# Contracting the second score product over 64 rows instead of 128

**Profiler page.** The page is one execution under the profiler, slowest core; times in us unless marked ns, Lnnn a source line. Parts: engine busy times, 40 slices in busy tenths (PEclk is TensorE's granted clock), DMA queues, the critical chain, the costliest instruction groups (busy, mean ns, idle before and its releaser), DMA issues.

```text
span 2590.9 us, 41905 instructions
## 1 busy us (share of the span) xinstructions
PE 2437.1 (94%) x17212; PEld 2185.0 (84%) x17212; DVE 1362.5 (53%) x2461; ACT 784.0 (30%) x1320; POOL 1060.6 (41%) x592
## 2 busy tenths in 40 slices
PE   7999988899899999999989999888998999999999
PEld 7866678677788899999988767786777889999999
DVE  8567765545554744441074677655555547444400
ACT  3233222244333222222222332222443342222211
POOL 4322333275652334444433223322756433444443
PEclk9999999999999999999999999999998999999999
DMA  4211111100000222223321111111000002222233
GB/s 149 66 41 33 44 34 38 50 1 1 25 26 17 66 90 90 90 90 98 98 73 59 41 41 41 33 33 49 1 1 26 25 18 73 90 91 90 90 98 106
DMA packets 40076, 144.39 MB, mean 56 GB/s; under 512 B 4432, under 2 KB 4560, under 8 KB 39760
## 3 DMA queue, kind: packets, MB, share of 16 engines
q1 hardware_dynamic: 39888, 141.72, 17.1%
HBM read 139.60 MB, written 2.10 MB: 55 GB/s over the span
## 4 chain that ended last, share of the span: by engine, by line
PE 80%; DVE 13%; issue 3%; ACT 2%; POOL 1%; DMA 1%; SPq 0%; DVEq 0%; ACTq 0%; POOLq 0%
PE pb L555 60%; PE pb L833 8%; PE pb L683 3%; DVE mbuf L1267 3%; PE pb L824 3%; DVE kh L1206 2%; PE pb L744 2%; PE pb L821 1%; DVE ebuf L1251 1%; DVE proj L1189 1%; PE pb L624 1%; POOL parts L439 1%; DVE proj L1216 1%; DVE mbuf L1272 1%; ACT parts L993 0%
## 5 line engine op out<-in xcount | busy, mean ns | idle before, releaser
L439 POOL TENSOR_TENSOR parts<-raw,parts 128x1024 fp32r<-128x1024 f32 x248 | 607.1, 2448 | 1050.6 <-ACT parts L993 1050.1
L555 PE MATMUL pb<-mix,parts 128*128 128x264 f32 x5376 | 838.0, 295 | 29.0 <-POOL parts L439 19.7
L555 PE MATMUL pb<-proj_r,parts 128*128 128x264 f32 x6208 | 853.0, 285 | 1.0 <-POOL parts L439 1.0
L555 PEld LDWEIGHTS pb<-proj_r,parts 128*128 128x128 f32 x6208 | 796.9, 189 | 1.5 <-issue 1.4
L555 PEld LDWEIGHTS pb<-mix,parts 128*128 128x128 f32 x5376 | 728.9, 194 | 68.2 <-issue 44.3
L993 ACT ACTIVATE parts<-raw 128x1024 fp32r<-128x1024 f32 x248 | 262.5, 1058 | 819.4 <-PE pb L555 819.3
L833 PE MATMUL pb<-v_tok,mbuf 128*128 128x64 f32 (+3 forms) x1600 | 235.8, 285 | 3.4 <-DVE o_tok L1359 1.3
L833 PEld LDWEIGHTS pb<-v_tok,mbuf 128*128 128x128 f32 (+1 forms) x1600 | 203.9, 189 | 41.5 <-issue 16.0
L956 ACT ACTIVATE ebuf<-ebuf 128x528 f32<-128x528 f32 (+4 forms) x240 | 110.9, 464 | 322.3 <-DVE ebuf L1251 196.9
L974 ACT ACTIVATE ebuf<-pb,negmax 128x528 f32<-128x528 f32 x160 | 112.1, 700 | 314.5 <-DVE negmax L1331 314.4
L1194 DVE TENSOR_TENSOR h<-h,pb 128x528 f32<-128x528 f32 x48 | 33.7, 703 | 261.6 <-PE pb L555 261.6
(11 more groups left out here) (174 smaller groups left out, 2641.4 us busy)
## 6 DMA issues: line engine op xcount, KB each, us to landing
raw<-w_stream SPq DMA_DIRECT2D x250, 512.0 KB, 3.5
w_head<-w_heads SPq DMA_DIRECT2D x8, 512.0 KB, 4.8
h<-x_t SPq DMA_DIRECT2D x8, 264.0 KB, 6.6
out_t<-h SPq DMA_DIRECT2D x8, 256.0 KB, 4.8
con<-consts SPq DMA_DIRECT2D x1, 1652.5 KB, 10.3
par<-params SPq DMA_DIRECT2D x1, 340.0 KB, 4.7
con<-consts SPq DMA_DIRECT2D x1, 128.0 KB, 6.8
```

The lines of the kernel that those rows point to most:

```text
L439: nc.gpsimd.tensor_tensor(parts[:, n % PARTS, 1, :], w, parts[:, n % PARTS, 0, :].bitcast(FP32), ALU.subtract).then_inc(split.sem, 1)
L555: last = nc.tensor.matmul(pb[rows_, 2 * p + a, 0:HALF], lhs_t, rhs[:, a * HALF:(a + 1) * HALF], start=start, stop=stop)
```

**Timings so far.**

| | before |
|---|---|
| median of 3 runs | 2592.98 us (2585.74 to 2594.21) |
| profiled execution | 2592.98 us, span 2590.9 us |
| TensorE matmul (PE) busy | 2437.1 us, 94% of the span, 17212 instructions |
| TensorE weight load (PEld) busy | 2185.0 us, 84%, 17212 |
| VectorE / ScalarE / GpSimd busy | 53% / 30% / 41% |
| mean granted TensorE clock | 0.975 of full speed |
| chain that ended last | PE 80%, DVE 13%, issue 3%, ACT 2%, POOL 1%, DMA 1% |

**Task.**

```python
def softmax_probs(qb, k, scale):
    s = jnp.einsum('bqhd,bkhd->bhqk', qb, k).astype(jnp.float32) * scale
    return jax.nn.softmax(s, axis=-1)

# differential attention, for each block of queries
p = softmax_probs(qb, k, scale).reshape(b, DIFF_HEADS, 2, qb.shape[1], t)
amap = p[:, :, 0] - lam_full * p[:, :, 1]
o = jnp.einsum('bhqk,bkhd->bqhd', amap.astype(v.dtype), v)

# mLSTM, for each chunk of 128 tokens and each direction
s = jnp.einsum('blhd,bshd->bhls', qc, kc).astype(jnp.float32) * w_intra
num = (jnp.einsum('bhls,bshv->blhv', s, vc) + ...)
```

**Modification.** The zero half of `other` is no longer written. The second product of each score takes only the head's own 64 rows of both operands, in the differential attention and in the mLSTM. The first product, over 128 rows, stays.

```diff
                 link(nc.gpsimd.tensor_scalar(lead[across, :], moving, 1.0, None, ALU.mult))
-                if hd < 2:
-                    link(nc.gpsimd.memset(other[across, :].bitcast(FP32), 0.0))
                 nc.gpsimd.tensor_tensor(other[own, :], moving, lead[own, :].bitcast(FP32), ALU.subtract).then_inc(stacks.sem, 1)
...
                     c = c * T + j * P
-                    k_both = proj_r[:, c:c + P]
+                    own = head_rows(hd)[0]
+                    k_both, k_lead = proj_r[:, c:c + P], proj_r[own, c:c + P]
                     if hi - lo == T:
                         product(1, k_both, tile_of(proj_r, lead), True, False)
-                        product(1, k_both, tile_of(proj_r, other), False, True).then_inc(qk_ps.sem, 1)
+                        product(1, k_lead, tile_of(proj_r, other, rows_=own), False, True).then_inc(qk_ps.sem, 1)
                     else:
                         o = pb[:, 2, 0:hi - lo]
                         nc.tensor.matmul(o, k_both, tile_of(proj_r, lead, lo, hi), start=True, stop=False)
-                        nc.tensor.matmul(o, k_both, tile_of(proj_r, other, lo, hi), start=False, stop=True).then_inc(qk_ps.sem, 1)
+                        nc.tensor.matmul(o, k_lead, tile_of(proj_r, other, lo, hi, own), start=False, stop=True).then_inc(qk_ps.sem, 1)
...
                     c = c * T + i * P
+                    own = head_rows(hd)[0]
 
                     product(n % 2, proj_r[:, c:c + P], tile_of(proj_r, lead), True, False)
-                    product(n % 2, proj_r[:, c:c + P], tile_of(proj_r, other), False, True).then_inc(s_ps.sem, 1)
+                    product(n % 2, proj_r[own, c:c + P], tile_of(proj_r, other, rows_=own), False, True).then_inc(s_ps.sem, 1)
```

**Predicted.** The prediction took TensorE to be the limit, with 80% of the span's chain of waits through it. Row changes (7 us at most, likely half) less about 1 us for memsets summed to +2 us: 2595 us, range 2582 to 2614.

**Effect.** Change in run time: +1.4%.

The kernel after takes 2628.31 us (median of 4 runs, 2627.06 to 2630.75), the kernel before 2593.6 us beside it: 1.0141 times as long, 95% interval 1.0124 to 1.016. The granted TensorE clock is the same (0.974 after, 0.975 before), so the clock does not explain the difference.

The account below looks back on a forecast made before the run.

Parts of the forecast that it names:

- TensorE is the limit there, and loses what its matmuls lose: In a differential-stage step, score matmuls follow value matmuls without a gap; gains or losses reach the end almost whole.
- 64 rows are no faster than 128: Second half of each score product: same columns streamed, same counts of matmuls and loads, no gain per matmul expected.
- The price of a change of rows: Score products, 160 changes from 128 rows to 64 and 160 back: about 22 ns each, 7 us at most, likely half.
- the evidence that the prediction held against a stall: The 16-row value products, which already change rows at about 22 ns a change, were said to speak against a full drain.
- The rival: Each entry into 64 rows first lets the running matmul finish: 171 ns, 160 times, giving 2620 us; chance 0.2.
- The memsets: Eight memsets go, 4.3 us of GpSimd; no TensorE wait in the step is for the stacks; about 1 us credited.

**Why the prediction was wrong.**

The main cause of the 1.41% (2593.6 to 2628.31 us): at each change between 128 and 64 rows TensorE did not load the next weights under the running matmul. Within one set of rows the load starts 3 ns after the matmul before has started, and matmuls of 264 columns are 121 ns apart, taken from the end of one to the end of the next; from 128 rows to 64 the load starts about 70 ns before that matmul ends, and the two ends are 317 ns apart. The 160 score products pay this once on the way in, 196 ns with 264 columns and less in the narrower mLSTM products, 30.7 us in all. On the way back 64 of the 80 in the mLSTM pay about as much again (308 ns instead of 111; 12.0 us in all), and those of the differential attention 55 ns. Some 10 us of this fell into waits that were there: 5.4 us into idle time of TensorE in the mLSTM, mostly behind VectorE, and 3.9 us into a hold-up ahead of the differential value products. With the change in the differential attention alone the kernel took 2607.17 us, in the mLSTM alone 2616.04, against 2591.96 before.

- **That TensorE is the limit there, and loses what its matmuls lose, held in the differential attention.** Its step grew from 3.46 to 3.66 us; 80 steps make 16 us, and 15.2 were measured. In the mLSTM it held in part: TensorE had idle time there, mostly behind VectorE, and 5.4 us of the cost fell into it.
- **That 64 rows are no faster than 128, held.** With both differential products over 64 rows, which leaves out one term of the score, the four score matmuls of a step took 0.76 us, as with 128 rows. Their loads have a mean of 195 ns against 198.
- **The price of a change of rows failed: 22 ns by the prediction, 196 ns in the trace.** This is the term of the sum that was mis-sized, with 320 x 22 = 7 us at most for ways in and back; they came to 45.6 us before what was given back. It was read from the busy time of the value products: two 16-row matmuls cover 2 x 242 ns, less 321 for the last one leaves 163, against 141 for 128 rows. But 321 ns is the mean of the two. The second alone takes 0.27 us (start us, us; kernel before):

```profile
770.93 0.27 PE L833 MATMUL pb<-v_tok,mbuf 16*128 16x128 f32 x1
```

The first takes 372 ns, and the two start 213 ns apart. Nor does that distance hold the price, as the rows don't change between them. The entry lies ahead of the first, and there the trace of the kernel before has 302 ns end to end in the differential attention where neighbours of the same rows have 112, and 321 ns on the way back to 128 rows where they have 121. So the evidence that the prediction held against a stall was itself a stall of 190 and 200 ns, hidden because busy time counts the whole record of a held-up matmul as work.

- **The rival was the right mechanism.** The prediction named a change that lets the running matmul finish, 171 ns 160 times and 2620 us, and gave it 0.2. Measured are 196 ns with 264 columns, and exits from the mLSTM products on top. Its distance of 147 ns averaged in the way back from 16 rows; with the 121 ns of neighbours on the same rows, 318 less 121 gives 197. The Trainium skill, "TensorEngine Tiling (Array Packing)", Key Properties, says that a change of tiling mode drains TensorE; the trace agrees in that little overlap is left, with 317 ns end to end instead of 121 and an overlap of 70 ns instead of 163.
- **The memsets bring nothing that shows.** The prediction credited about 1 us for the eight that went. With them kept, the two halves of the change lost 39 us together, the whole change without them 35 us, and the spread of the runs is as large as that difference.

What counts is which part of the array the rows take, and not their bare number: with 112 rows for half of the second products the kernel took 2593.22 us, ratio 1.0007 (0.9995 to 1.0019), and 128 to 112 rows end to end was 122 ns. The Trainium skill, "TensorE: Matmul & The Clock Gate", Terms, has masks that select strips of 32 rows; 112 rows then take all four strips, as 128 do, and 64 take two, which fits these distances. A drain at a change of tiling mode fits them as well, and no run was made to tell the two apart. In the trace of before, a 64-row product over rows 0 to 63 is followed in two places by one over rows 64 to 127; the overlap is 70 ns there too, which speaks for the strips, but the columns of the weights change with the rows (16 to 128).

The Trainium skill, "TensorE: Matmul & The Clock Gate", Part 3, The mechanism, says that loads overlap with running matmuls only when their row masks differ. Here it was the other way: loads for the same rows overlapped (163 ns between the matmuls), loads for other rows did not (70 ns). That holds where one set of rows lies inside the other, and also where they share none: with both differential products over 64 rows, the odd heads' scores on rows 64 to 127 follow 16-row products on rows 0 to 15, at 318 ns and an overlap of 70. The measurement decides for streams of products like these.

**What to carry to other kernels.**

Zeros in a contraction were free on TensorE here, and they kept a stream of matmuls on the same rows; cutting them away bought no time and cost up to 196 ns at a change. Where short contractions can't be avoided, put those of the same rows next to each other, as with both differential products over 64 rows, where the one entry took the place of a change that was there (from 16 rows) and the time was that of before (2593.59 us against 2591.96, with one term of the score left out). Read the price of a change from end-to-end distances of neighbouring matmuls on either side of it, not from busy time or means by shape.

**What the runs showed of the hardware that was not expected.**

- The overlap of the two matmuls at a change of rows (by modelled ends) is the same 70 ns whether the rows go from 128 to 16, 16 to 128, 128 to 64, 64 to 128 or from rows 0 to 15 to rows 64 to 127; neighbours on the same rows overlap by 158 to 163 ns in the products compared here.
- The kernel before already pays for such changes around its 16-row value products (in the differential attention 302 ns in and 321 out, where neighbours have 112 and 121; in MLA 248 in), but no run tried to take them out, and what that would be worth is open.
- A change in the columns of the weights from 16 to 128 on 128 rows cost nothing (109 ns, overlap 161), yet from the 64-column SSD products to 128-column dense ones the overlap is 70 ns as well. What decides for columns was not tried.
